# Moving a softmax exponential two chunks later, and spreading the hand-over from the first expert product to the second

### What is the reference?

```python
q = (hf @ w_q).reshape(T, PEER_HEADS, 2, PEER_DHALF)
scores = jnp.einsum('thpd,pnd->thpn', q, sub_keys)
sv, si = lax.top_k(scores, PEER_TOPK)
cand = (sv[:, :, 0, :, None] + sv[:, :, 1, None, :]).reshape(T, PEER_HEADS, -1)
cv, ci = lax.top_k(cand, PEER_TOPK)
e_idx = take(si[:, :, 0], ci // 16) * N_KEYS + take(si[:, :, 1], ci % 16)
gates = jax.nn.softmax(cv, axis=-1)
# a block of tokens:
ue = jnp.take(u_tab, ei, axis=0)
a = jnp.einsum('thkd,td->thk', ue, xi)
wgt = jax.nn.gelu(a) * gi
ve = jnp.take(v_tab, ei, axis=0)
return jnp.einsum('thk,thkd->td', wgt, ve)
```

### What was edited?

Four edits, all around the end of the selections and `FILL`:

- The exponential of the third and the fourth selection is issued at chunk step 24 and no longer at 22.
- SP starts the first four `vraw` loads right behind its wait for the stored gates; the load of `u` chunk 88 and the read-back of the first gates follow these. Before, the order was chunk 88, the wait, the read-back, then `vraw`.
- POOL's fifth gather no longer waits for the stored gates.
- ACT and DVE wait for the stored gates at step 4 of `FILL` (6 before) and then do one weighted chunk a step: `weigh`, `part_w` and `low_w` of chunks 0 to 3 at steps 4 to 7, and the first three v halves at steps 5 to 7.

```diff
-EXP_STEP = (11, 11, 22, 22)
+EXP_STEP = (11, 11, 24, 24)
@@ SP
-            load_u(PRE)
             for i in range(2):
                 sp.wait_ge(stage_out[i], 16 * (LAID * NBT // 16))
+            for k in range(VR):
+                load_v(0, k, 0)
+            load_u(PRE)
             sp.wait_ge(gate_add, 16 * SLOTS)
             load_g(0)
-            for k in range(VR):
-                load_v(0, k, 0)
@@ POOL, gather(j)
-                if j == RING // 2:
-                    for i in range(2):
-                        pool.wait_ge(stage_out[i], 16 * (LAID * NBT // 16))
@@ ACT
-                if j == FILL - 2:
+                if j == 4:
                     for i in range(2):
                         act.wait_ge(stage_out[i], 16 * (LAID * NBT // 16))
-                    part_w(0, 0)
-                    part_v(0, 0)
-                    part_w(1, 1)
-            part_v(0, 1)
-            part_w(2, 2)
-            part_v(0, 2)
+                if j >= 4:
+                    part_w(j - 4, j - 4)
+                if j >= 5:
+                    part_v(0, j - 5)
             gelu(PRE - 1)
-            part_w(3, 3)
@@ DVE
-                if j == FILL - 2:
+                if j == 4:
                     for i in range(2):
                         dve.wait_ge(stage_out[i], 16 * (LAID * NBT // 16))
                     dve.wait_ge(gate_add, 16 * SLOTS)
-                    weigh(0, 0)
-                    weigh(0, 1)
-                    low_v(0, 0)
-                    low_w(0, 0)
-                    low_w(0, 1)
-            low_v(0, 1)
-            weigh(0, 2)
-            low_w(0, 2)
-            low_v(0, 2)
-            for k in range(3, GR - 1):
+                if j >= 4:
+                    weigh(0, j - 4)
+                    low_w(0, j - 4)
+                if j >= 5:
+                    low_v(0, j - 5)
+            for k in range(4, GR - 1):
                 weigh(0, k)
                 low_w(0, k)
```

### Where does the old version spend its time?

The page is one execution under the profiler, slowest core; times in us unless marked ns, Lnnn a source line. Parts: engine busy times, 40 slices in busy tenths (PEclk is TensorE's granted clock), DMA queues, the critical chain, the costliest instruction groups (busy, mean ns, idle before and its releaser), DMA issues.

```text
span 1705.8 us, 23135 instructions
## 1 busy us (share of the span) xinstructions
PE 1616.3 (95%) x8238; PEld 1372.2 (80%) x8238; DVE 1320.6 (77%) x2726; ACT 689.8 (40%) x1036; POOL 657.5 (39%) x450
## 2 busy tenths in 40 slices
PE   3999999994999999999998999999989999999996
PEld 3887777774899999999997998998966677676775
DVE  7479776888489899979957988988965555556689
ACT  3334565424334345545453343343233333333332
POOL 2000000002035778687744743844714432332311
PEclk9999999997999999999999999999999999999999
DMA  7423224462676657577789988988979999999962
GB/s 271 167 82 124 87 99 163 148 208 76 238 259 200 174 163 186 156 220 175 209 246 349 371 331 319 390 318 328 327 259 381 404 361 356 341 383 366 351 238 81
DMA packets 181682, 422.29 MB, mean 248 GB/s; under 512 B 33600, under 2 KB 66496, under 8 KB 181568
## 3 DMA queue, kind: packets, MB, share of 16 engines
q1 hardware_dynamic: 91472, 264.44, 43.6%
q0 software_dynamic: 57200, 139.58, 24.2%
q10 hardware_dynamic: 32896, 16.78, 3.5%
HBM read 375.55 MB, written 45.15 MB: 247 GB/s over the span
## 4 chain that ended last, share of the span: by engine, by line
PE 72%; DVE 20%; DMA 4%; ACT 2%; issue 2%; DVEq 0%; POOL 0%; SPq 0%; ACTq 0%; POOLq 0%
PE bank L1686 21%; PE bank L1687 21%; PE bank L1688 21%; PE bank L1965 3%; DVE one L1474 2%; DVE wlo L1306 2%; DVE one L1472 2%; DVE one L1476 2%; DMA gates_by_key<-stage 1%; DVE raw L996 1%; DMA vraw<-in_v_tab_dram 1%; PE bank L1914 1%; PE bank L1779 1%; PE bank L1764 1%; DVE stats L1007 1%
## 5 line engine op out<-in xcount | busy, mean ns | idle before, releaser
L1686 PE MATMUL bank<-act_hi,whi 128*128 128x384 f32 (+1 forms) x1352 | 482.1, 357 | 11.6 <-ACT gelz L872 4.3
L1687 PE MATMUL bank<-act_lo,whi 128*128 128x384 f32 (+1 forms) x1352 | 473.4, 350 | 0.0
L1688 PE MATMUL bank<-act_hi,wlo 128*128 128x384 f32 (+1 forms) x1352 | 473.3, 350 | 0.0
L1686 PE MATMUL bank<-vhi,eh 128*128 128x512 f32 x768 | 304.7, 397 | 8.8 <-DVE vlo L1514 8.8
L1687 PE MATMUL bank<-vlo,eh 128*128 128x512 f32 x768 | 301.2, 392 | 0.0
L1688 PE MATMUL bank<-vhi,el 128*128 128x512 f32 x768 | 300.5, 391 | 0.0
L1686 PEld LDWEIGHTS bank<-act_hi,whi 128*128 128x128 f32 x1352 | 256.3, 190 | 28.6 <-issue 9.2
L1514 DVE TENSOR_TENSOR vlo<-vraw,vhi 128x512 fp32r<-128x512 f32 x256 | 176.3, 698 | 126.4 <-ACT vhi L925 125.7
L1687 PEld LDWEIGHTS bank<-act_lo,whi 128*128 128x128 f32 x1352 | 256.2, 190 | 14.3
L1688 PEld LDWEIGHTS bank<-act_hi,wlo 128*128 128x128 f32 x1352 | 255.8, 189 | 13.3
L662 POOL DMA_INDIRECT gates_by_key<-selW,selS x128 | 237.9, 1859 | 68.2 <-issue 46.6
(11 more groups left out here) (235 smaller groups left out, 1993.6 us busy)
## 6 DMA issues: line engine op xcount, KB each, us to landing
raw<-in_u_t_dram SPq DMA_DIRECT2D x128, 512.0 KB, 6.3
vraw<-in_v_tab_dram SPq DMA_DIRECT2D x256, 256.0 KB, 6.3
raw<-in_wblk_dram SPq DMA_DIRECT2D x61, 512.0 KB, 4.1
raw<-in_w_modt_dram SPq DMA_DIRECT2D x48, 512.0 KB, 4.0
gring<-gates_by_key SPq DMA_DIRECT2D x32, 768.0 KB, 8.5
gates_by_key<-stage ACTq DMA_DIRECT2D x8, 2048.0 KB, 11.4
gelu_ahead<-gelz SPq DMA_DIRECT2D x20, 768.0 KB, 4.2
gback<-gelu_ahead SPq DMA_DIRECT2D x40, 384.0 KB, 6.9
```

The source lines that it names most:

```text
L1686: mm(o, wh, mh, start=start, stop=False)
L1687: mm(o, wh, ml, start=False, stop=False)
L1688: return mm(o, wl, mh, start=False, stop=stop)
```

### What were the times without the change?

| | us |
|---|---|
| median of three runs | 1709.21 |
| range of the runs | 1707.66 to 1709.5 |
| profiled execution | 1707.66 |
| its span | 1705.8 |
| PE busy | 1616.3 |
| DVE busy | 1320.6 |
| ACT busy | 689.8 |
| POOL busy | 657.5 |

### Did it help?

New time over old: 1.0154, so slower.

The changed kernel takes 1734.69 us in the median of four runs (1733.91 to 1735.7), the kernel before 1708.43 (four runs): 1.0154 times as long, 95% interval 1.0137 to 1.0172, or 26.3 us more. Forecast were 1732.0 us and a range of 1718 to 1741.

A forecast was written before the change was run, and what follows sets the result against it. PE, busy 1616.3 of 1705.8 us, was taken as the bound. The exponential's 14.4 us plus 9.3 us for the other three edits made 23.7 us on 1707.66, 1731.4 profiled, stated as 1732 us; range 1718 to 1741.

The forecast's parts named there:

- The exponential: Third and fourth selection: DVE held 7.7 us, PE waits 5.6 and 5.8 us plus 1.5 each of low clock, 14.4 us.
- The store: Last 2 MB store of gates: more gathers beside it delay landing by 3 us (0 to 6.4), to 900.4.
- The read-back: First gates' read-back, behind four v loads and a u load: 8.2 us after the store, at 908.6; at least 4.4.
- PE's wait for the gelu of 84: FILL step 4: the gelu stands behind the first weighing, so PE waits 10.7 us and goes on at 910.4.
- The chain of steps 5 to 7: FILL: gelu, high and low parts, dots, weighing and copies through ACT and DVE take 6.6 us a step.
- The restart with chunk 90: End of FILL: PE takes up chunk 90 at 939.7 instead of 930.37, costing 9.3 us; bounds 2.5 to 12.7.
- The sum: Whole kernel: 14.4 and 9.3 us make 23.7 us, with nothing taken back later; 1732 us said.
- B: Selections and FILL: one-hot rows come in time and the 4.3 and 3.8 us waits vanish; faster, 1698 us; chance 0.05.
- A: Exponential costs as forecast, but the FILL edits are neutral or win, read-back in time: 1716 to 1723 us; chance 0.13.
- C: FILL: store starves behind gathers, 6.4 us late or more, u loads stop PE; 15 to 20 us, 1739 to 1745; chance 0.10.
- D: Selections: the exponential's move is hidden, only the FILL edits cost, 9.3 us: 1718.5 us; chance 0.04.
- E: Groups: neither cost shows, as the delay is taken back there: 1709 us; chance 0.02.

The follow-up runs named there:

- the edit alone: Kernel before with only the exponential of the third and fourth selection moved from chunk step 22 to 24: 1723.85 us, 1.0081.
- The kernel with gates first: Changed kernel with the exponential back at step 22 and the gates read back ahead of the v loads, POOL not waiting: 1712.85 us, 1.0021.
- edit 4 with gates first and a waiting POOL: Kernel before with weighings spread from step 4, gates read back ahead of the v loads, POOL's wait kept, chunk 88's load behind them: 1707.38 us, 0.9991.
- the hand-over alone: Changed kernel with the exponential back at step 22, so only the other three edits against the kernel before: 1717.81 us, 1.0051.
- POOL's freedom alone: Kernel before with only POOL's fifth gather no longer waiting for the stored gates: 1712.56 us, 1.0014.
- the kernels with fewer dots: Kernel before with five dots moved from FILL into the groups: 1710.12 us with the weighing spread from step 4, 1708.13 us without.
- the weighings first: Kernel before with step 6's first two weighings and their low parts ahead of that step's two dots on DVE: 1706.80 us, 0.9988.

### Why was the prediction right, and where its steps were not?

**The exponential.** Forecast were 5.6 and 5.8 us of wait and 1.5 us of low clock behind each, 14.4 in all. The waits are 5.43 and 5.74. The idle DVE (7.72 and 7.73) and, in the third selection, the start of its summing line (726.60 against 726.55) were forecast to 0.1 us. By its time the step was right as well: the edit alone cost 14.7 us. The term that was mis-sized is the clock. In the trace of the changed kernel the store's issue is 8.1 + 8.3 = 16.4 us late, so some 2.7 us per wait lie beside the wait itself. I had read one stretch of 4 us behind each of the waits of 2.1 and 4.3 us, 1.5 us missing, where the whole is 1.7; and behind the new waits it is twice that, 3.4 us of full speed, of which 0.7 pass, in the mean of the two, while PE still waits. The upper bound of 17.4 allowed for that. Two more changes between the selections nearly cancel: the wait of 1.35 us at 859.52 is new, and the 1.7 us of low clock that followed a wait of 2.05 us before don't follow the same wait now (1.97 us). In the edit alone 0.6 us come back from the wait for the gelu, which shrinks to 3.62.

**The store.** Forecast 27.7 us to landing, measured 28.3, between the bounds. The reason given, more gathers and an earlier start, is borne out by the traces: 28.3 and 28.8 us for eight that begin with it, 25.6 and 25.8 for eight that begin 5 us behind it, 24.7 and less for four. How early they begin is in part luck, as in three kernels without edit 1 they began 1.3 us behind the store too. The 1.3 us that the load of chunk 88 was to give back are about right: 24.7 against 23.5 for gathers that start 5 us behind the store. The Trainium skill, "DMA: Bandwidth & Descriptors", section "Queues, rings and completion order", has each DMA engine take turns between queues by the packet. Worked out as in the prediction, with every queued gather ahead of the store, the landing would have been 31.1 us. No run came there: eight and two more gathers instead of four cost the store 25.8 - 23.5 = 2.3 us where they start 5 us behind it, and 28.8 - 24.2 = 4.6 where they start 1.3 us behind it, so the 7.6 us of the six are never paid in full. The profile's packets of these stores are small (16.78 MB in 32896, 510 bytes each), which was the prediction's condition.

**The read-back.** Forecast 8.2 us from the store's landing, measured 10.4. It landed 7.7 us after its own issue, close to the 8.2; put at nothing, without a reason, were the 2.6 us in which SP issues five loads (917.47 to 920.03) ahead of it. The read-back that was moved behind others in its queue pays twice, for their bytes and for their issue. The kernel with gates first gets both back (10.21 us of idle DVE instead of 14.45), and edit 4 with gates first and a waiting POOL costs nothing: spreading by itself costs nothing, and the hand-over's price is that edits 2 and 3 make the store and the read-back land late for a weighing at step 4.

**PE's wait for the gelu of 84.** Forecast 10.7 us, measured 13.5 in the changed kernel and 11.7 in the hand-over alone. The difference to the forecast is that of the two steps before, 0.6 + 2.2 = 2.8.

**The chain of steps 5 to 7.** Forecast 6.6 us a step, measured 935.35 - 928.93 = 6.42. Right, but where the dots were taken out of the links the restart stayed where it was: DVE's sum of work decides when chunk 90 starts.

**The restart with chunk 90.** Forecast 9.3 us for the hand-over. In the hand-over alone the rows give just that, 939.64 - 930.37, with a store 1.9 us earlier and a read-back 2.6 + 8.5 - 8.2 = 2.9 us later than counted and a shorter chain. The misses cancel, so that this number fits so well is luck. In the changed kernel it is 27.9 - 16.4 = 11.5 us, within the bounds of 2.5 to 12.7, and 26.3 - 14.7 = 11.6 by the medians.

**The sum.** 23.7 us forecast, 26.3 measured. In the trace 2.2 us more are the hand-over's (11.5 against 9.3) and 2.0 edit 1's (16.4 against 14.4), mostly its clock; the median is lower than the trace. The prediction's last step has a slip: 1731.4 and the 1.5 by which the median lies above the profiled execution make 1732.9, not 1732. That nothing is taken back in the groups was right.

**The rivals.** B, a faster kernel, fell with the 7.7 us at DVE's summing line. A's condition, a read-back before ACT misses it, isn't met: it waited 18.5 us. In C the store was to land 6.4 us late and the loads of u to stop PE; the changed kernel has 3.6 us and 5.5 us of waiting of ACT for them, which PE did not feel. But a mechanism near to C's exists: with POOL's freedom alone the store lands late, the load of chunk 89 behind it in SP's list is issued late, and that kernel is slower, where I had expected it faster. The prediction had no price for it, since "What POOL's freedom wins, dots that find their rows landed, is in this path" leaves out the loads. D is refuted by the edit alone; E by the groups.

**Left open.** Of the 1712.85 - 1707.38 = 5.5 us that POOL's freedom costs with gates first, 2.8 are the store's later landing (25.6 against 22.8) and 2.2 the read-back's (7.0 against 4.8) by their rows; they were not varied apart, and part of it is the start of the gathers (5.0 us behind the store in the one trace, 1.3 in the other; at 5.0 a kernel with the same store and POOL's wait has 23.4 us and not 22.8). Nor was a version tried in which the loads of u behind `FILL` don't stand behind v loads that wait for a buffer, which hold up the kernels with fewer dots.

### What carries over to other kernels?

An operation may be moved by the slack between its end and the first instruction that needs it, and no further: read the two rows, count the consumer's engine as blocked for the excess, and add the low clock behind PE's idle time. When a consumer is moved forward, the transfer that feeds it has to move forward with it; here the same pull-forward of the weighing cost nothing with its read-back at the head of the queue and POOL's gathers held back, and 8 to 9 us with the read-back behind five loads. And a wait that holds back transfers may be protecting others: before removing it, list what is in flight in that stretch, who waits for it, and which transfers are issued only behind it.

### What did the runs show of the hardware that was not expected?

The clock that goes missing behind a wait of PE comes in two sizes in these traces, and the length of the wait does not tell which. Behind the last wait of the hand-over before it is 1.7 us of full speed after 3.76 us (0.77 and 0.81 in two stretches of 4 us). It is 1.7 us after 3.01, 4.04 and 4.98 us as well, and 3.4 after 3.17, 3.62, 3.97, 4.70 and 6.60 us. The clearest pair is a wait of 3.97 us (the exponential at 23) and one of 4.04 us (the weighings first):

```profile
928.00:932.00 4.00, 1.84 (x6) 1.84 (x7) 3.72 (x5) 2.46 (x5) 0.48 (x1) 0.58 0.47 153
932.00:936.00 4.00, 4.00 (x16) 4.00 (x15) 4.00 (x7) 1.58 (x2) 3.39 (x3) 0.56 1.01 389
```

```profile
916.00:920.00 4.00, 2.32 (x10) 2.33 (x11) 2.79 (x6) 1.94 (x4) 0.43 (x1) 0.82 1.03 409
920.00:924.00 4.00, 4.00 (x19) 3.91 (x18) 2.25 (x5) 1.57 (x3) 0.00 (x0) 0.75 1.03 415
```

4 x (0.42 + 0.44) = 3.4 us are missing in the first, 4 x (0.18 + 0.25) = 1.7 in the second. Around 2 us there may be none at all: the wait for one-hot rows in the fourth selection is 2.05 us long before and followed by 1.7 us of low clock, and 1.97 us long in the changed kernel and followed by none. For a sum this means two prices, 1.7 and 3.4 us, for a wait of 3 to 5 us, and what is paid may change from one execution to the next. The low stretch costs the kernel only where no later wait takes it up.

When the competing gathers start matters to the landing of the 2 MB store as well as their number, and the sign turns with it. Eight that start with the store instead of 5 us behind it make it 2.5 to 3.2 us later (28.3 and 28.8 against 25.6 and 25.8). Four make it 0.5 to 1.5 us earlier (22.8 against 23.5, 24.2 and 23.2 against 24.7). Each figure is one traced execution.
